# Regrouping the short attention steps where one head hands over to the next

### What is the reference?

```python
def one_block(args):                     # 128 queries; 8 heads, 2048 keys
    qn, qr, qb = args
    s = einsum('bqhd,bkhd->bhqk', qn, k_nope) + einsum('bqhr,bkr->bhqk', qr, k_rope)
    s = s.astype(float32) * scale
    mask = key_chunk[None, :] <= q_chunk[:, None]     # chunks of 64
    p = softmax(where(mask, s, -inf), axis=-1)
    return einsum('bhqk,bkhd->bqhd', p, v)
```

### What was edited?

A group no longer reaches across heads. An odd head's steps `q` = 2, 1, 0 make one group, with halves [2] and [1, 0]; the next head's 0, 1, 2 make another, with halves [0, 1] and [2]. Each has six units. Head 0 keeps [0, 1] as a group and 2 by itself. The last head ends in a group of 2, 1, 0. One value piece of the next head is projected at step turn 5 (`q` = 2) instead of turn 6 (`q` = 1). No instruction's shape changes.

```diff
-V_STEPS = {(3, 0): 0, (4, 1): 1, (6, 1): 2, (7, 0): 3}
+V_STEPS = {(3, 0): 0, (4, 1): 1, (5, 0): 2, (7, 0): 3}
...
-SHORT = 1
+SHORT = 2
...
-    for n, (_, q) in enumerate(STEPS_B):
-        if n and q <= SHORT and STEPS_B[n - 1][1] <= SHORT:
+    for n, (h, q) in enumerate(STEPS_B):
+        joins = n > 0 and q <= SHORT and STEPS_B[n - 1][0] == h and STEPS_B[n - 1][1] <= SHORT
+        if joins and not (h == 0 and q == SHORT):
             groups[-1].append(n)
...
+def parts(group):
+
+    cut = len(group) // 2 + (len(group) % 2 and STEPS_B[group[0]][1] < STEPS_B[group[-1]][1])
+    return group[:cut], group[cut:]
...
-          [[(n, i) for n in part for i in range(2)] for part in (g[:len(g) // 2], g[len(g) // 2:])] for g in GROUPS]
+          [[(n, i) for n in part for i in range(2)] for part in parts(g)] for g in GROUPS]
```

### Where does the old version spend its time?

One profiled execution on the slowest core, in us unless ns is written; L12 is line 12 of the kernel. 1 busy time (PEld: TensorE's weight loads), 2 busy tenths in 40 slices (PEclk: granted clock), 3 DMA queues, 4 the chain that ended last, 5 costly groups with the idle time before them and its releaser, 6 DMA issues. The chain is left out here.

```text
span 2344.7 us, 40491 instructions
## 1 busy us (share of the span) xinstructions
PE 2143.8 (91%) x13020; PEld 1812.9 (77%) x13021; DVE 1646.6 (70%) x3062; ACT 1237.8 (53%) x2109; POOL 448.0 (19%) x257
## 2 busy tenths in 40 slices
PE   7999999999899999999989998499999999999960
PEld 6888888898677877787877887478888888888850
DVE  5444444565778878778775887779898877777746
ACT  5333333323667666676772221167676665655537
POOL 0000000000100000000001111124443543435326
PEclk9999999999899999999999998599999999999985
DMA  4111112343000000000034442589999987878837
GB/s 186 64 63 63 63 71 77 123 132 111 5 6 6 18 6 17 8 6 11 6 134 163 149 144 92 220 325 368 347 395 359 367 291 282 298 270 283 289 81 277
DMA packets 82063, 361.84 MB, mean 154 GB/s; under 512 B 25809, under 2 KB 37841, under 8 KB 65809
## 3 DMA queue, kind: packets, MB, share of 16 engines
q1 hardware_dynamic: 68992, 318.88, 35.9%
q0 software_dynamic: 11520, 41.16, 7.2%
q10 hardware_dynamic: 1440, 0.37, 0.1%
HBM read 291.97 MB, written 68.94 MB: 154 GB/s over the span
## 5 line engine op out<-in xcount | busy, mean ns | idle before, releaser
L2378 DVE TENSOR_TENSOR w_raw<-w_raw,w_hi 128x2048 fp32r<-128x2048 f32 x128 | 286.9, 2283 | 0.0
L1195 POOL TENSOR_TENSOR qT_lo<-q_raw,qT_hi 128x512 fp32r<-128x512 f32 x32 | 40.9, 1278 | 1126.0 <-ACT qT_hi L1139 1126.0
L1158 ACT CAST prT_hi<-pT 128x512 fp32r<-128x512 f32 (+1 forms) x288 | 162.6, 565 | 157.9 <-PE pT L1062 157.0
L1277 DVE TENSOR_TENSOR prT_lo<-pT,prT_hi 128x512 fp32r<-128x512 f32 (+1 forms) x288 | 188.1, 656 | 53.5 <-ACT prT_hi L1158 51.4
L2168 PE MATMUL eH<-w_hi,at_tok 128*128 128x512 f32 x512 | 206.8, 404 | 1.6 <-DVE at_tok L2371 1.6
L2169 PE MATMUL eH<-w_hi,at_tok 128*128 128x512 f32 x512 | 203.9, 398 | 0.0
L1268 DVE TENSOR_REDUCE mx<-pS 128x1 f32<-128x512 f32 (+2 forms) x320 | 191.2, 608 | 13.5 <-PE pS L1052 6.8
L98 POOL TENSOR_TENSOR cell<-cell 128x1 f32<-128x1 f32 x66 | 78.1, 1183 | 446.6 <-ACT y L2296 176.9
L2284 ACT CAST w_hi<-w_raw 128x2048 fp32r<-128x2048 f32 x64 | 122.6, 1915 | 74.7 <-issue 43.0
L1150 ACT ACTIVATE pr<-pS,nmx 128x512 f32<-128x512 f32 (+3 forms) x240 | 151.1, 640 | 14.4 <-DVE nmx L1272 14.0
L1062 PE MATMUL pT<-ident,pr 128*128 128x128 f32 x828 | 150.3, 275 | 8.3 <-DVE prT_lo L1277 8.0
(11 more groups left out here) (428 smaller groups left out, 6034.7 us busy)
## 6 DMA issues: line engine op xcount, KB each, us to landing
w_raw<-in_w SPq DMA_DIRECT2D x96, 2048.0 KB, 8.4
xt<-in_x_t SPq DMA_DIRECT2D x9, 1024.0 KB, 7.8
xs<-in_x SPq DMA_DIRECT2D x8, 1024.0 KB, 5.0
scratch_h<-hp SPq DMA_DIRECT2D x16, 512.0 KB, 2.7
scratch_z<-hp SPq DMA_DIRECT2D x16, 512.0 KB, 3.6
fz<-scratch_z SPq DMA_DIRECT2D x16, 512.0 KB, 7.3
out<-fz SPq DMA_DIRECT2D x16, 512.0 KB, 2.6
scratch_xT<-xT_hi SPq DMA_DIRECT2D x7, 1024.0 KB, 3.9
```

The lines of the kernel that those rows point to most:

```text
L1158: nc.scalar.copy(ph[:, u % RING, 0:w], T[u % NTB][:, 0:w]).then_inc(t_hi, 1)
L1277: v.tensor_tensor(pl[:, u % RING, 0:w], T[u % NTB][:, 0:w], ph[:, u % RING, 0:w].bitcast(F32), ALU.subtract).then_inc(t_lo, 1)
L2378: v.tensor_tensor(w.words(side)[:, at], w.words(side)[:, at].bitcast(F32), w.hi[:, at].bitcast(F32), ALU.subtract).then_inc(w.lo_ready if ...
```

### How long did it take before?

| | |
|---|---|
| time, median of 3 | 2348.78 us (2348.72 to 2349.41) |
| profiled execution | 2346.46 us, span 2344.7 us |
| mean granted TensorE clock | 0.964 |
| TensorE matmul busy | 2143.8 us (91%) |
| VectorE busy | 1646.6 us (70%) |
| ScalarE busy | 1237.8 us (53%) |

### What happened to the run time?

The edit cost 0.54% of the run time.

| | before | after |
|---|---|---|
| time, median of 5 | 2348.72 us (2345.94 to 2349.41) | 2359.43 us (2358.06 to 2361.30) |
| profiled execution | 2346.46 us, span 2344.7 us | 2361.30 us, span 2359.4 us |
| mean granted TensorE clock | 0.964 | 0.963 |
| TensorE matmul busy | 2143.8 us | 2149.5 us |
| VectorE busy | 1646.6 us | 1647.8 us |

The kernel became slower: ratio 1.0054, interval 1.0043 to 1.0065, which is 10.1 to 15.3 us. The medians lie 10.7 us apart and the two profiled executions 14.8 us, since the profiled one after the change was the longest of its five.

What follows compares the result with a forecast made beforehand. The prediction took TensorE to bound the kernel where the change acts. From 2348.8 us it took 3 us for three hand-overs at 1 us each and added 1 us for the end: 2346.8 us, range 2342 to 2351.

Steps and rivals of the forecast that it cites:

- the bound and the room: Around the hand-overs TensorE bounds; only its idle time, 2.87 us per hand-over, could be won, at most 8.6 us in all.
- three units between scores and projection as cover: Half [0, 1]: three units instead of one before the projection would cover part of the waits of 0.77 and 0.46 us.
- two smaller reasons: At the hand-overs: one value piece leaves the crowded half, and short waits for low halves thin; neither priced separately.
- its term of minus 1 us per hand-over: Gain claimed at each of the three hand-overs from less TensorE waiting: 1 us each, 3 us in all.
- one value piece less in the crowded half: Before half [0, 1]: one value piece has left the crowded half, counted towards the 1 us gain per hand-over.
- the waits for low halves would thin out: Over the attention, 16.3 us in 41 waits would thin where three units follow two pieces instead of one or two.
- the wait for the divided output stays: At the hand-over the 0.79 us wait should stay, as a fold and the next step's first product still neighbour.
- no second one: At the hand-over a second neighbouring pair of fold and first product now has no scores between; no size given.
- the end: Last group drains six units instead of three without scores to cover them: an estimated 1 us lost.
- The rival: VectorE, four score pieces in four successive halves, finishes last: 1.6 us per hand-over, 1 us drain, 2354.6 us; chance 0.07.

### Why was the prediction wrong?

**The main cause.** Joining the step `q` = 2 with 1 and 0 puts two tiles of two score pieces, or four tiles of one, into each of four halves of the schedule in a row, where before only the halves [1, 0] and [0, 1] were so full. Every such half fills all four score banks. VectorE then works off all their maxima before the first low half, and ScalarE two casts before the first exponential. TensorE, which is the bound, waits for both. That cost 3.37 us at each of the three hand-overs and 3.30 us at the end of the last head, 13.4 us in the trace, and the median rose from 2348.72 to 2359.43 us. With the cut between the heads and the moved value piece kept, and only the steps of `q` = 2 left alone, the kernel took 2347.44 us, ratio 1.0000 to before, with -0.02 us per hand-over. With the joined steps kept, and only two instructions moved forward (a low half ahead of the third tile's maximum in the halves with four tiles, an exponential ahead of the second cast in every joined half), 3.37 us fell to 1.15 us per hand-over and the median to 2352.79 us. The end fell from 3.30 to 0.94 us, but about 1.20 us of that is the granted clock, which after the change fell at the end and here did not.

**Right: the bound and the room.** TensorE sets the pace there, no work is added or removed, and only its idle time could change. It did, in the other direction: 3.09 us of idle time at the first hand-over became 5.48 us, while the hand-over as a whole grew by 3.35 us.

**Wrong, the step that failed: three units between scores and projection as cover.** The prediction said that the projections on either side of the half [0, 1] waited, 0.77 and 0.46 us, since only one unit (256 keys of a step) stood in that half, and that three would fill the wait; this and two smaller reasons made its term of minus 1 us per hand-over, where 3.37 us more was measured. The wait of 0.46 us behind [0, 1] did go. But units are no free filling. Each needs one of two transpose banks, which comes free when VectorE has taken the low half, and VectorE was busy with the maxima of four tiles until 761.20 us. TensorE had its two banks full by 760.1 us, and the third unit waited 1.52 us. The cover was counted on TensorE's side alone; VectorE's and ScalarE's order in the same half was not gone through, and filling the half [2] with four score pieces was charged at nothing. With one low half moved ahead of the third maximum this wait went, and 1.10 us per hand-over came back.

**Wrong: one value piece less in the crowded half.** The prediction counted it as part of the gain that a value piece was no longer projected behind [1, 0]. The wait of the key projection there did not shrink, 0.77 us became 1.04 us, since it waits for the first exponential of its own half and not for its neighbours; two units stood ahead of it before and after, so that the fuller [0, 1] behind it could not cover it. A new wait of 0.88 us stood behind [2], which had its two tiles in two halves before, so that banks of the first were free when the second was done. With the first exponential moved ahead of the second cast, both waits went and 1.35 us per hand-over came back. With the piece put back in its old place, the kernel lost 3.08 us per hand-over instead of 3.37: the piece is worth 0.3 us.

**Wrong: the waits for low halves would thin out.** They grew from 16.3 to 20.7 us over the attention, and 1.80 us of that is one wait at the end of the last head.

**Right: the wait for the divided output stays.** 0.79 us became 0.76 us, and no second one came.

**Wrong in size: the end.** 1 us was charged for six units that drain without scores, as about one longest wait, although the row that it named had 1.6 us as the longest; 3.30 us was measured. The joined halves bring waits of 0.97 and 1.80 us there too, where before there was one of 0.91 us, and behind them the granted clock fell to 0.57 for 4 us. With the value piece put back in its old place the same waits stood there, the clock stayed at 1.00 and the end lost 2.10 us, so that the clock's part is 1.20 us.

**The rival had the mechanism, and a chance of 0.07.** The one way to a slower kernel that the prediction told named VectorE with four score pieces in each of four halves in a row, and priced it with one wait of 1.6 us per hand-over. The wait came (1.52 us), with three more of 0.36, 0.88 and 0.40 us and the clock at the end; its sum of 2354.6 us was still short of the 2359.43 us measured.

**What stays open.** Leaving `q` = 2 alone also removes the two halves with four pieces that the kernel before had: its waits of 0.66, 0.77 and 0.46 us are gone there, and others of 0.23, 0.71, 0.52 and 0.79 us stand in their place, so that the cut by itself may have a price that the zero hides. With both instructions moved, 1.15 us per hand-over is still lost; at the first hand-over only 0.38 us of it is idle time of TensorE, and 0.73 us is counted as its busy time for the same instructions at the same clock. After the change 0.96 us of the 3.35 us is counted so. The Trainium skill, "Perfetto Trace Analysis", "Tensor Engine Instruction (MATMUL, LD_WEIGHTS)", says that the profiler estimates the ends of matmuls. So part of the waiting may be counted as busy, but no run here shows it. Why the clock fell at the end in some kernels and not in others stays open, too.

### What carries over to other kernels?

Before two short stages are merged, lay the merged stage out on every engine in its own order, and ask at which place in it the instruction stands that gives a buffer back; more units on the bounding engine bring a wait of their own if each of them needs a buffer that another engine frees only at the end of a longer list. Merging also uses up the ring: as soon as one stage's pieces fill all the banks, everything behind them waits for that stage itself and no longer for the one before. If stages are to be merged, spread the freeing instructions (here the first low half and the first exponential) between the longer lists at the same time; here that gave back 2.22 of 3.37 us, and the kernel with `q` = 2 left alone was still the faster one.

### What did the runs show of the hardware?

Behind waits of 0.97 and 1.80 us, in 4 us of which TensorE was busy for 2.20 us, the granted clock fell (to 0.57 over 4 us after the change, a mean of 0.92 over the last steps) in two of three kernels whose last group has the same instructions and these same waits: after the change and with only the odd heads joined. In the third, with the value piece back, TensorE was busy for 2.20 of 4 us as well, and the clock stayed at 1.00. The same last steps, from the output of `q` = 5 to the last one, thus took 21.85 or 20.65 us, 1.20 us apart, and a cost read from one profile there would have been off by that much.
